# A hybrid decoder layer on eight cores: the merge of three branches split in two, with the next convolution between

### Which function is being tuned?

```python
xn = _rmsnorm(x, norm_g)
proj = xn @ w_in
(h, b_gate, c_gate, g_conv, p_shift, g_rwkv, q_mem, g_mem,
 m_conv, m_rwkv, m_mem) = jnp.split(proj, _in_split_points(), axis=-1)
y_conv, conv_new = _short_conv(c_gate * h, conv_w, conv_b, conv_state)
y_conv = b_gate * y_conv * jax.nn.silu(g_conv)
y_rwkv, shift_new, wkv_new = _rwkv7(p_shift, shift_state, wkv_state, ...)   # a scan over the tokens
y_rwkv = y_rwkv.astype(x.dtype) * jax.nn.silu(g_rwkv)
y_mem = _mem_attention(q_mem, mem_k, mem_v).astype(x.dtype) * jax.nn.silu(g_mem)
merged = (jax.nn.sigmoid(m_conv) * (y_conv @ w_branch[0])
          + jax.nn.sigmoid(m_rwkv) * (y_rwkv @ w_branch[1])
          + jax.nn.sigmoid(m_mem) * (y_mem @ w_branch[2]))
return x + merged @ w_out, conv_new, shift_new, wkv_new
```

### What does the change do?

The merge of a piece is two jobs. `merge_cm` does the parts of convolution and memory (i = 0, 2) and keeps their sum in a new f32 buffer `K.P`; it follows the piece's memory attention. `merge_r` does the recurrence's part (i = 1) and adds `K.P`; seven of the next piece's eight convolutions now stand ahead of it, the eighth behind the memory attention, whose four heads stand together with no convolution between. For the last piece the gates of the recurrence's part (`rg`) are computed ahead and kept in `K.Tr`, and only the products (`rb`) and the output stand behind the last unit; eight weight tiles are added for this. The samples' merge is split too: their recurrence part with piece 2, the rest with piece 3, and their output ahead of the last `merge_r`. The transposes and copies of the samples' shift rows (`fs`) move from the end of the kernel to just ahead of `merge_r` of piece 2. The output waits for each row of tiles of the merge by itself. In the recurrence, the state matmul of each step writes 128 rows instead of 64, two small matmuls change places in every second step, and the shift buffers `mb` hold one block instead of two, with POOL copying the carried column. Buffers: `Tm` lies on the convolution's `Hc` and `Tg` as before, `Sm` now has two buffers by turns, and convolution waits for the last merge part ahead of it. `P` lies over the buffers of memory attention and over `mg`, so the two do not run at once.

```diff
...
+W_RG = 77
+W_RB = 81
+NWALL = 85
...
+    out += [pair(cols(O_MR, 2 * q), cols(O_MR, 2 * q + 1)) for q in range(4)]
+    out += [_tile_w(w_branch[1][:, q * 256:(q + 1) * 256]) for q in range(4)]
...
-            return [("mg", PS, key[1], i) for i in range(3)]
+            return [("mg", PS, key[1], 1)] if key[2] == "r" else [("mg", NP - 1, key[1], i) for i in (0, 2)]
+        if k == "rg" or k == "rb":
+            return [(k, key[1] // 2)]
         if k == "out":
-            return [("out", key[1], 2 * key[3] + a) for a in range(2)] if key[1] != "S" else [("out", PS, 2 * key[3] + a) for a in range(2)]
+            return [("out", key[1], 2 * key[3] + a) for a in range(2)]
...
-    def merge(self, p):
+    def merge_cm(self, p):
+        for ct in range(8):
+            for i in (0, 2):
+                for x in "gb":
+                    self.main(("mg", p, ct, i, x), 4)
+            if p == NP - 1:
+                self.main(("mgS", ct, "cm"), 4)
+
+    def merge_r(self, p):
         ready = UNITS[LAST[p]].at + 20.0 + 18.0 if p < NP - 1 else T_END + 18.0
         while self.z < ready:
             self.z = next(self.places)
+        for q in range(7 if p == PS else 0):
+            self.main(("fs", q), 1)
         for ct in range(8):
-            for i in (0, 2, 1):
-                for x in "gb":
-                    self.main(("mg", p, ct, i, x), 4)
+            if p == NP - 1:
+                self.main(("rb", ct), 4)
+                continue
+            for x in "gb":
+                self.main(("mg", p, ct, 1, x), 4)
             if p == PS:
-                for x in "gb":
-                    self.main(("mgS", ct, x), 3)
-
-    def out(self, p):
-        tiles = [(p, li) for li in range(4)] + ([("S", 0)] if p == PS else [])
+                self.main(("mgS", ct, "r"), 2)
+
+    def out(self, pp, n):
...
+        self.merge_cm(0)
         for p in range(1, NP):
-            self.merge(p - 1)
-            self.out(p - 1)
+            for j in range(7):
+                self.conv(p, j)
+            self.merge_r(p - 1)
+            self.out(p - 1, 4)
             if p + 1 < NP:
                 self.norms([("nrm", p + 1, li) for li in range(4)])
                 self.side.append(("lora", p + 1))
                 if p + 1 == PS:
                     self.side.append(("lora", "S"))
             for h in range(4):
-                self.conv_mem(p, h)
+                self.mem(p, h, "q0 q1 g0 g1 s0 s1 den o0 o1")
+            self.conv(p, 7)
+            self.merge_cm(p)
             assert not self.side, self.side
             if p + 1 < NP:
                 assert self.end(("lora", p + 1)) < UNITS[LAST[p]].at - 2.0, (p, self.end(("lora", p + 1)), UNITS[LAST[p]].at)
-        self.merge(NP - 1)
-        self.out(NP - 1)
+        for ct in range(8):
+            self.main(("rg", ct), 4)
+        self.out("S", 1)
+        self.merge_r(NP - 1)
+        self.out(NP - 1, 4)
...
     def merge_sample(key):
-        z, (ct, x) = PLAN.at[key], key[1:]
+        z, (ct, part) = PLAN.at[key], key[1:]
         yield z[0]
         o = bank(key)
-        if ct == 0 and x == "b":
+        if part == "r" and ct == 0:
+            E.wait_ge(S["pool_po"], (LAST[PS], "y"))
+        elif ct == 0:
             E.wait_ge(S["pool_sa"], (NB - 1, "y"))
-        for i in range(3):
-            if i > 0:
-                yield z[i]
-            wt = weights(("mg", PS, ct, i))
-            src = K.xnS if x == "g" else (K.yCS, K.yRS, K.yMS)[i]
+        srcs = [(1, K.yRS)] if part == "r" else [(0, K.yCS), (2, K.yMS)]
+        n, ws = len(srcs), PLAN.needs(key)
+        for q in range(2 * n):
+            if q > 0:
+                yield z[q]
+            x, a = divmod(q, n)
+            wt = weights(ws[a])
+            src = srcs[a][1] if x else K.xnS
             for kc in range(8):
-                ins = mm(o[:, i * 128:i * 128 + 128], wt[:, kc, 128 * (x == "b"):128 * (x == "b") + 128], src[:, kc, :], kc == 0, kc == 7)
-        ins.then_inc(S["pe_mg"].up(("S", ct, x)), 1)
-        if x == "b":
-            for i in range(3):
-                spent(("mg", PS, ct, i), "pe_mg", ("S", ct, x))
+                ins = mm(o[:, q * 128:q * 128 + 128], wt[:, kc, 128 * x:128 * x + 128], src[:, kc, :], kc == 0, kc == 7)
+        ins.then_inc(S["pe_mg"].up(("S", ct, part)), 1)
+        for w in ws:
+            spent(w, "pe_mg", ("S", ct, part))
+
+    def last_r(key):
+        z, (x, ct) = PLAN.at[key], key
+        w, p = (x, ct // 2), NP - 1
+        yield z[0]
+        o = bank(key)
+        wt = weights(w)
+        if x == "rb":
+            E.wait_ge(S["pool_po"], (LAST[p], "y"))
+        src, c = K.xnT[p % 2] if x == "rg" else K.yR[p % 2], 128 * (ct % 2)
+        for kc in range(8):
+            if kc % 2 == 0 and kc > 0:
+                yield z[kc // 2]
+            ins = mm(o[:, :], wt[:, kc, c:c + 128], src[:, kc, :], kc == 0, kc == 7)
+        ins.then_inc(S["pe_mg"].up(key), 1)
+        if ct % 2 == 1:
+            spent(w, "pe_mg", key)
+
+    def shift_rows(key):
+        q = key[1]
+        yield PLAN.at[key][0]
+        o = bank(key)
+        E.wait_ge(S["act_pr"], (LAST[PS], "raw"))
+        E.wait_ge(S["act_lora"], ("raw", "S"))
+        for ti in range(4 * q, min(4 * q + 4, 25)):
+            ins = tr(o[0:NB, (ti % 4) * 128:(ti % 4 + 1) * 128], K.pls[:, ti, :], K.ident[:])
+        ins.then_inc(S["pe_end"].up(("sh", q)), 1)
 
     def out(key):
         z, (p, li, hf) = PLAN.at[key], key[1:]
-        pw = PS if p == "S" else p
         yield z[0]
         o = bank(key)
-        E.wait_ge(S["pool_mg"], ("S", 7) if p == "S" else (p, 7))
+        if p == "S":
+            E.wait_ge(S["pool_mg"], ("S", 7))
         src = K.mgS if p == "S" else K.mg
         for a in range(2):
-            wt = weights(("out", pw, 2 * hf + a))
+            wt = weights(("out", p, 2 * hf + a))
             for kc in range(8):
                 if kc % 4 == 0 and a + kc > 0:
                     yield z[2 * a + kc // 4]
+                if p != "S":
+                    E.wait_ge(S["pool_mg"], (p, kc))
...
-            rows = slice(0, 64) if x == 0 else slice(0, 128)
             for h in range(2):
-                mm(S0[HS(x), G * 128 + 64 * h:G * 128 + 64 * h + 64], K.XZY[HS(x), 2 * h + G, 64:128], K.LV[HS(x), 2 * h + G, :], h == 0, False)
-            if c == 1:
-                E.wait_ge(S["act_sc"], (g, "wt", 1))
-            for h in range(2):
-                mm(MB[c % 2][HS(h), cc], K.tok[rows, G, 2, HS(h)], K.tok[rows, G, 3, HS(h)], True, False)
+                open_(S0[HS(x), G * 128 + 64 * h:G * 128 + 64 * h + 64], K.XZY[HS(x), 2 * h + G, 64:128], K.LV[HS(x), 2 * h + G, :], h == 0, False)
+            if x == 0:
+                early_m(c)
             if c > 0:
                 E.wait_ge(S["pe_sc"], (g, "O", c - 1))
             elif g >= 1:
                 E.wait_ge(S["dve_po"], (g - 1, "c"))
             for h in range(2):
                 mm(O[HS(h), cc], K.tok[HS(x), G, 3, HS(h)], K.SBK[HS(x), h, G, 192:256], True, False)
+            if x == 1:
+                early_m(c)
+
+        def early_m(c):
+
+            G, x = divmod(c, 2)
+            rows = slice(0, 64) if x == 0 else slice(0, 128)
+            for h in range(2):
+                mm(MB[c % 2][HS(h), c * 64:c * 64 + 64], K.tok[rows, G, 2, HS(h)], K.tok[rows, G, 3, HS(h)], True, False)
         E.wait_ge(S["act_sc"], (g, "lv"))
         early(0)
         for c in range(4):
             G, x = divmod(c, 2)
             cc = slice(c * 64, c * 64 + 64)
             yield chain_at(c)
-            E.wait_ge(S["act_sc"], (g, "wt", x))
+            if c == 0:
+                E.wait_ge(S["act_sc"], (g, "wt", 1))
             if c > 0:
                 E.wait_ge(S["dve_sc"], (g, "m0", c - 1))
             elif u.first:
                 E.wait_ge(S["act_sc"], (g, "m0"))
             else:
                 E.wait_ge(S["dve_sc"], (g - 1, "end"))
-            mm(S0[HS(x), G * 128:G * 128 + 128], K.WT[:, G, x, :], M0[:, :], False, True).then_inc(S["pe_sc"].up((g, "U", c)), 1)
+            open_(S0[:, G * 128:G * 128 + 128], K.WT[:, G, :, :].rearrange("p x t -> p (x t)"), M0[:, :], False, True).then_inc(S["pe_sc"].up((g, "U", c)), 1)
...
-        for q in range(7):
-            yield T_FIN + 21.0 + 1.0 * q
-            E.wait_ge(S["dve_end"], (("m", 1), "cp", "cp", ("cs", 0), ("cs", 1), ("sh", 0), ("sh", 1))[q])
-            o = ps[(4, 5, 6, 2, 3, 4, 5)[q]]
-            for ti in range(4 * q, min(4 * q + 4, 25)):
-                ins = tr(o[0:NB, (ti % 4) * 128:(ti % 4 + 1) * 128], K.pls[:, ti, :], K.ident[:])
-            ins.then_inc(S["pe_end"].up(("sh", q)), 1)
...
-            if j == 0 and p > 0:
-                E.wait_ge(S["pool_mg"], ("end", p - 1))
+            if K.tm_before[key] is not None:
...
-            dst = K.mbs[ct][:, :, 1:9] if u.sample else K.mb[ct][:, 256 * u.blk + 1:256 * u.blk + 257]
+            dst = K.mbs[ct][:, :, 1:9] if u.sample else K.mb[ct][:, 1:257]
...
```

(172 more changed lines are left out.)

76 lines of the change are left out of this document (39 added, 37 removed).

### What does the profiler show before the change?

The page is one execution under the profiler, slowest core; times in us unless marked ns, Lnnn a source line. Parts: engine busy times, 40 slices in busy tenths (PEclk is TensorE's granted clock), DMA queues, the critical chain, the costliest instruction groups (busy, mean ns, idle before and its releaser), DMA issues.

```text
span 2408.2 us, 56025 instructions; the slowest of 8 cores (2389.6 to 2408.2 us)
## 1 busy us (share of the span) xinstructions
PE 2005.8 (83%) x21481; PEld 1153.4 (48%) x21707; DVE 1394.9 (58%) x3486; ACT 1234.3 (51%) x3109; POOL 825.2 (34%) x1534
## 2 busy tenths in 40 slices
PE   2787788887899978888999788777779999888898
PEld 1454444664544534444545444354545555544344
DVE  2564565556556556667666756566655655666532
ACT  2455455666655545555445544455545555555312
POOL 1332233442333323334443333342323333233332
PEclk9999799776899979999999889976659999899999
DMA  7358235992355364544656645332123433445585
GB/s 158 53 94 160 48 61 92 148 150 37 63 88 90 57 142 78 84 76 76 123 89 115 137 70 84 68 58 36 29 70 58 85 71 72 106 84 80 88 162 116
DMA packets 99438, 214.04 MB, mean 89 GB/s; under 512 B 43081, under 2 KB 45282, under 8 KB 99142
## 3 DMA queue, kind: packets, MB, share of 16 engines
q0 software_dynamic: 49744, 165.96, 41.7%
q1 hardware_dynamic: 49430, 44.49, 7.2%
HBM read 360.50 MB, written 15.86 MB: 156 GB/s over the span
## 4 chain that ended last, share of the span: by engine, by line
PE 60%; DVE 15%; ACT 12%; issue 7%; DMA 3%; POOL 2%; DVEq 0%; ACTq 0%; SPq 0%; POOLq 0%
PE ps L185 57%; PE ps L188 4%; ACT L191 3%; DVE s_dense L208 2%; DVE s_M L201 2%; ACT s_dense L191 2%; ACT s_XZY L194 1%; DVE s_xt L208 1%; DVE s_XZY L205 1%; DVE s_R L205 1%; ACT s_xnb L191 1%; DVE s_SBK L205 1%; ACT s_rn L191 1%; DMA s_R<-ck 1%; ACT s_m L191 1%
## 5 line engine op out<-in xcount | busy, mean ns | idle before, releaser
L185 PE MATMUL ps<-s_xnT,s_ring 128*128 128x512 bf16 (+1 forms) x4218 | 924.2, 355 | 68.2 <-DVE s_dense L208 29.7
L185 PEld LDWEIGHTS ps<-s_xnT,s_ring 128*128 128x128 bf16 x4384 | 402.6, 104 | 297.6 <-issue 69.7
L224 POOL DMA_DIRECT2D s_ring<-wall x284 | 164.2, 579 | 670.8 <-PE ps L185 643.4
L194 ACT CAST s_XZY<-ps 128x256 bf16<-128x256 f32 (+2 forms) x816 | 257.4, 336 | 240.5 <-PE ps L185 236.7
L191 ACT ACT_TABLE_LOAD x153 | 196.3, 1283 | 172.0 <-PE ps L185 148.4
L205 DVE TENSOR_TENSOR s_XZY<-ps,s_XZY 128x128 bf16<-128x128 f32 (+1 forms) x672 | 176.9, 285 | 131.9 <-ACT s_XZY L194 99.0
L185 PE MATMUL ps<-s_XZY 64*64 64x64 bf16 (+1 forms) x4704 | 186.7, 212 | 54.9 <-DVE s_XZY L205 41.7
L191 ACT ACTIVATE s_dense<-ps 128x512 f32<-128x512 f32 (+1 forms) x208 | 120.4, 582 | 211.4 <-PE ps L185 199.7
L208 DVE SCALAR_TENSOR_TENSOR s_dense<-s_dense,ps 128x512 f32<-128x512 f32 (+2 forms) x176 | 116.4, 662 | 174.5 <-PE ps L185 87.7
L185 PEld LDWEIGHTS ps<-s_XZY 64*64 64x64 bf16 x4704 | 132.3, 112 | 176.5 <-DVE s_XZY L205 128.1
L214 DVE CAST s_U<-ps 64x128 bf16<-64x128 f32 x272 | 76.7, 284 | 124.4 <-PE ps L185 121.8
(11 more groups left out here) (248 smaller groups left out, 4278.2 us busy)
## 6 DMA issues: line engine op xcount, KB each, us to landing
s_ring<-wall POOLq DMA_DIRECT2D x284, 512.0 KB, 6.5
s_xt<-xall SPq DMA_DIRECT2D x34, 512.0 KB, 9.0
y<-s_xt SPq DMA_DIRECT2D x17, 512.0 KB, 3.5
s_R<-ck POOLq DMA_DIRECT2D x16, 512.0 KB, 9.0
s_R<-cv POOLq DMA_DIRECT2D x8, 512.0 KB, 9.4
s_dense<-rdd SPq DMA_DIRECT2D x16, 256.0 KB, 5.0
s_dense<-cv POOLq DMA_DIRECT2D x8, 512.0 KB, 10.4
s_R<-swkv SPq DMA_DIRECT2D x16, 256.0 KB, 7.3
```

The lines of the kernel that those rows point to most:

```text
L185: return self.put(self.e.matmul(out, lhsT, rhs, start=start, stop=stop))
L194: return self.put(self.e.copy(out=out, in_=in_))
L224: return self.e.dma_start(out=out, in_=in_)
```

### How fast was the old version?

| | before |
|---|---|
| median of 3 runs | 2406.9 us |
| runs | 2399.83, 2406.9, 2538.06 us |
| profiled execution, its own time | 2409.22 us |
| span of its slowest core (core 0) | 2408.2 us |
| spans of the eight cores | 2389.6 to 2408.2 us |
| PE busy | 2005.8 us, 83% |
| DVE busy | 1394.9 us, 58% |
| ACT busy | 1234.3 us, 51% |
| POOL busy | 825.2 us, 34% |
| PE's share of the chain that ended last | 60% |

### What was expected?

The prediction took PE's static order of work to decide where the change acts. Its sum: 2407 - 70 - 4 + 34 = 2367, about 5 less for the higher clock: 2362 us, with 2322 to 2408 in 8 of 10 cases.

### What happened to the run time?

The kernel now needs 1.2% less time.

| | before | after |
|---|---|---|
| ratio of times, 95% interval | 1 | 0.9883 (0.9855 to 0.991) |
| undisturbed executions | 2399.8 to 2408.8 us | 2376.7, 2377.5 us |
| span of the slowest core | 2408.2 us (core 0) | 2375.7 us (core 4) |
| granted clock of that core, mean | 0.889 | 0.899 |
| PE busy | 2005.8 us | 1943.6 us |

Two of the four executions of the changed kernel (2476.6 and 2483.6 us) had one die at a granted clock near 0.81 and are left out of the ratio, as such executions of the kernel before are. The kernel became 1.2% faster, about 28 us.

What follows compares the result with a forecast made beforehand.

Steps and rivals of the forecast that it cites:

- The mechanism: On PE, dense matmuls leave the bare tail after the recurrence and land in recurrence units without dense work.
- within 2%: Whole kernel: time within 2% of before, chance 0.50; faster by over 2% 0.45, slower by over 2% 0.05.
- The tail: After the last unit: 320 of 384 merge matmuls leave, about 70 us; 25 shift-row transposes too, about 4 us.
- The delay of the recurrence: In the recurrence: about 5.3 units more are filled than before, 34 us dearer together.
- a higher clock: In the filled recurrence units: a higher granted clock takes about 5 us off the sum.
- The price of one unit: In the recurrence: a unit filled with roughly 13 us of dense matmuls costs about 6.4 us more than an empty one.
- The small parts: In the recurrence: the wider state matmul saves little; the one-block shift buffer adds small POOL copies ahead of each unit.
- memory heads without convolutions between them: In memory attention: PE waits for exponentials, so some gain is lost; no separate size in the sum.
- strongest way to a slower kernel: Memory heads packed alone, 12 heads stalling PE 5 us each, and merge-convolution buffer handovers give back all: 2425 us.
- filling of empty units: In the recurrence: convolutions pulled ahead land, with the merge work, in empty units from 560 to 640 and 1600 to 1800.

### Why was the prediction right, and where its sum was off?

**The main cause.** Dense work left a tail in which nothing ran beside it and went into the recurrence, where PE waits for other engines. With the last piece's two merge parts, its kept gates and the samples' parts put back behind the last unit, the kernel took 2426.8 us instead of about 2377: the tail after the last unit's output was 130 us instead of 43, and that output came only 34 us sooner. For the same work 87 us in the tail stand against 34 us beside the recurrence (41 on the median of the eight cores); that difference is the gain.

**The direction and the time.** Forecast were 2362 us and a range of 2322 to 2408; measured were 2377 us, 1.2% below the kernel before. The mechanism was the forecast one and "within 2%" was the likeliest class given. The forecast gain was 45 us, the measured one 28.

**The tail: near.** Forecast were 70 us less for 320 matmuls that leave the tail and 4 us less for the transposes of the shift rows. Measured from the last unit's output to the end were 123 us before and 43 after, 80 us less. Of these, 68 are the merge with the transposes among it (87 us before, 19 us of products after), and 10 are memory and convolution work that in the kernel before still stood between the last output and the merge, for which the forecast had no term. The forecast took the merge of the kernel before at 0.22 us for each matmul, and the chain bore it: pieces of 49 in 10.74 us. The Trainium skill, "TensorE: Matmul & The Clock Gate", Part 1, names 215.7 ns from start to start for 512 columns at 2.4 GHz. This trace has 219 ns at a granted clock of 1.00 (10.74 / 49) and agrees within 2%.

**The delay of the recurrence: the term that was too small.** The forecast held that 5.3 units more are filled, at 6.4 us each, 34 us together, and took 5 off for a higher clock: 29. Measured were 47 us: the last unit's output moved from 2285.1 to 2332.5 (57 us on the median of the eight cores). The recurrence itself ends with DVE's last state update, and that moved by as much as 66 us, from 2259.5 to 2325.4. The output moved less because before it followed that update by 26 us, with memory and convolution work still between, and now by 7.

The price of one unit was near. The last six units took 131 us with the last piece's work put back behind them and 172 us with it beside them: 21.9 and 28.7 us each, 6.8 us dearer. But seven units were filled that had been empty or nearly so: near 600 us three units went from 69 to 85 us, and from about 1600 on four went from 90 to 126, 52 us together or 7.4 each. In the four it is the convolutions that fill: with the convolutions behind the memory heads they took 96 us. And the 30 units between these two places, which held dense work in both kernels, took 28 us longer (947 us before, 975 after); for that the forecast had no term, and no run isolates it. From there to the last unit both kernels need about the same, 543 and 549 us: the last piece's merge parts took the places that its convolutions had left.

Seen from the last state update, the forecast took 74 us off and put 29 on, 45 in all; the profiles have 98 off (149 us to the end before, 50 after) and 66 on, 32 in all. Both terms were too small, and that the errors offset one another in part was luck.

The kernel with the last work put back ends 1.2% over the kernel before. Its tail holds 22 us of samples' matmuls that stood in the middle before and 14 us less of transposes and left-over work. Its last output comes 13 us later: the state update 32 us later (2291.5), less the 19 us by which the output follows it sooner.

**The clock.** Without dense work beside the recurrence the granted clock was lower than with it: 0.64 in the empty stretch of the kernel before, and from 2120 to 2280 it was 0.75 with the last work put back (PE busy 120 us) and 1.00 in the changed kernel (142 us). Such a mean is a mix of stretches at 0.5 and at 1.00, that is at 1.2 and at 2.4 GHz. Still a unit took 21.9 us there at the lower clock and 28.7 at the higher, so the clock didn't pay for the filling. Whether it gave back the forecast's 5 us is not shown: no run changes the clock alone. The same page of the Trainium skill, Part 1, says that "the default state is throttled, and activity releases the throttle"; the rows agree.

**The small parts.** The wider state matmul and the changed order of the step, put alone into the kernel before, gave a ratio of 1.0008 (0.9988 to 1.0028): as forecast, little. The matmul fell from 259 to 242 ns, and PE's wait before it grew from 71.8 to 79.0 us. The forecast named the single shift buffer and memory heads without convolutions between them as possible losses. Put alone into the kernel before, the buffer gave 0.9981 (0.9949 to 1.0013), and the four memory heads together with the convolutions behind them 1.0014 (1.0000 to 1.0028). The forecast's strongest way to a slower kernel, stalls of 5 us in each of 12 heads, did not come about: 60 us would be 2.5%.

**What the convolutions ahead are for.** The forecast treated them as filling of empty units. In the changed kernel with the convolutions behind the memory heads the ratio to the kernel before was 0.9942 (0.992 to 0.9963) against 0.9883, so they bring about half of the gain by the slowest cores (7 us by the mean of the eight cores' spans, 2368.6 against 2375.6). That kernel's last unit ended at the same time (2333.0 us), but 15.4 us of PE work that should have been done before, gate matmuls and the samples' output, stood behind it. Pulling work forward into the empty units at the end of the third piece (`p` = 2) makes room among the units of the last; without that room the last piece's parts push one another back into the tail.

What stays open: why the 30 units between the two formerly empty places take 28 us longer, and what the clock alone gives.

### What carries over to other kernels?

Price work in the tail at its full length, and work beside a latency-bound chain by the difference of two measured paces, with and without it. Then count every unit that gets fuller, and expect some delay also where units were full already: here the price of a unit was near, while the count was short and the full units had no term. Look at what stands between the last step of the chain and the tail before the change, as it changes too. Follow the moved work to the end: if the places before the end are already full, what is moved in at one side comes out at the other, and the places must be freed further ahead. A faster instruction in a chain that waits for another engine may only lengthen the wait, as it did here; look at its idle column before counting its saving.

### What did the runs show of the hardware that was not expected?

The recurrence beside no dense work took 21.9 us for a unit at a granted clock near 0.75, and 28.7 us at 1.00 with dense work beside it: whatever the higher clock gave back, the unit took longer. The two were not separated. And a state matmul with 128 columns of weights took 242 ns on average where one with 64 took 259 ns, for the same 128 columns of data; in that run two small neighbouring matmuls had changed places too, so the width alone is not shown to be the reason.
